# Hybrid attention layer on 8 cores: the two row halves of the index score are exchanged and added on VectorE instead of being summed by a TensorE product

## The edit

TensorE's product of `both` with `weighed` goes, and with it its turn in banks 0 and 1. VectorE copies `weighed`'s high half into the low half of `relu_ring` buffer 0 and the low half into the high half, and adds `weighed` and this copy into `score`. The mask term `inadm` no longer comes in with that addition but with the first weighing, and is zero in the high half, which a memset sets.

```diff
--- before.py
+++ after.py
@@ -121,7 +121,7 @@
         p.8.2 p.0.0 p.8.1 p.9.1 p.9.2 p.10.2 p.10.1 p.1.0 p.2.0 p.11.2 p.3.0 p.8.0 p.9.0 p.10.0 p.11.1 p.12.2 p.12.1
         p.4.0 p.13.2 p.13.1 p.5.0 p.14.1 p.6.0 own_sum.0 p.11.0 p.12.0 p.13.0 p.14.0 p.15.0 x_sum.0 q_idx_T.0 p.7.0
         p.15.1 cq_T.0 p.14.2 p.15.2 c_sum.0 p.16.1 p.17.1 p.16.0 p.17.0 p.18.0 kidx_T.0 p.16.2 p.17.2 rel.0 rel.1 p.19.0
-        rel.2 rel.3 p.18.1 cq_sum.0 b_kv.0 p.20.0 p.21.0 b_q.0 p.18.2 score.0 p.19.1 b_kv.1 p.19.2 b_kv.2 p.20.1 b_kv.3
+        rel.2 rel.3 p.18.1 cq_sum.0 b_kv.0 p.20.0 p.21.0 b_q.0 p.18.2 p.19.1 b_kv.1 p.19.2 b_kv.2 p.20.1 b_kv.3
         p.22.0 p.23.0 p.20.2 ka_T.0 ka_T.1 p.21.1 p.21.2 p.22.1 b_T.0 b_T.1 p.22.2 b_T.2 b_T.3 p.23.1 b_T.4 b_T.5 p.23.2
         b_q_T.0 p.32.0 ka_T.2 p.32.1 p.33.0 p.33.1 S.0 p.24.0 p.25.0 S.1 p.26.0 p.27.0 S.2 p.34.1 T.0 q_T.0 p.34.0
         p.35.0 T.1 p.36.0 p.35.1 PV.0 PV.1 p.28.0 p.29.0 p.30.0 p.31.0 T.2 p.36.1 S.3 p.37.0 p.38.0 PV.2 p.37.1 p.38.1
@@ -324,7 +324,7 @@
                 if last_part[chunk_of(c)] == index and c % KC < KC - 1:
                     n_used += 1
                     used_count[chunk_of(c)] = n_used
-            if kind in ("own_sum", "x_sum", "c_sum", "kidx_T", "q_idx_T", "cq_T", "cq_sum", "rel", "score", "b_q", "b_T",
+            if kind in ("own_sum", "x_sum", "c_sum", "kidx_T", "q_idx_T", "cq_T", "cq_sum", "rel", "b_q", "b_T",
                         "b_q_T", "ka_T", "q_T", "km_T", "S", "y"):
                 take_next(event)
             if kind == "b_kv":
@@ -779,7 +779,7 @@
                     m = index
                     wait_copied(act, ("mem", m))
 
-                    act.wait_ge(relu_used, IH // 2)
+                    act.wait_ge(relu_used, IH // 2 + 1)
                     copy(km_sq[:, m, :], kvm[:, m, 0:M_W], ACT.Square).then_inc(km_squared, 1)
                 if kind == "km_T":
                     act.wait_ge(consts_ready, 1)
@@ -943,8 +943,8 @@
                     wait_copied(dve, event)
                     if j == 0:
                         wait_copied(dve, ("cq_T", 0))
-                        nc.vector.tensor_scalar(weighed[:, :], relu_ring[:, 0, :], w_pair[:, INDEX_PAIRS[0]:INDEX_PAIRS[0] + 1], None, ALU.mult)\
-                            .then_inc(relu_used, 1)
+                        nc.vector.scalar_tensor_tensor(weighed[:, :], relu_ring[:, 0, :], w_pair[:, INDEX_PAIRS[0]:INDEX_PAIRS[0] + 1],
+                                                       inadm[:, :], ALU.mult, ALU.add).then_inc(relu_used, 1)
                     else:
                         pair = INDEX_PAIRS[j]
                         dve.wait_ge(relu_used, j)
@@ -953,16 +953,20 @@
                 if kind == "inadm":
 
                     dve.wait_ge(ndist_in, 16)
-                    then(nc.vector.tensor_scalar(inadm[:, :], ndist[:, :], MASKED_BELOW, INADMISSIBLE, ALU.is_lt, ALU.mult))
+                    nc.vector.memset(inadm[HIGH, :], 0.0)
+                    then(nc.vector.tensor_scalar(inadm[LOW, :], ndist[LOW, :], MASKED_BELOW, INADMISSIBLE, ALU.is_lt, ALU.mult))
                 if kind == "score":
-                    nc.vector.tensor_tensor(score[:, :], wait_filled(dve, event)[:, :], inadm[:, :], ALU.add)\
-                        .then_inc(free(event), 1)
+                    dve.wait_ge(relu_used, IH // 2)
+                    other = relu_ring[:, 0, :]
+                    nc.vector.tensor_copy(other[LOW, :], weighed[HIGH, :])
+                    then(nc.vector.tensor_copy(other[HIGH, :], weighed[LOW, :]))
+                    nc.vector.tensor_tensor(score[:, :], weighed[:, :], other, ALU.add).then_inc(relu_used, 1)
                 if kind == "topk":
 
                     if index:
                         dve.wait_ge(dve_own, score_steps[0])
                     else:
-                        wait_copied(dve, ("score", 0))
+                        dve.wait_ge(relu_used, IH // 2 + 1)
                     then(nc.vector.max(top8[:, :], score[:, :]))
                     score_steps[0] = mark(nc.vector.match_replace(score[:, :], top8[:, :], score[:, :], MARK))
                 if kind == "distances":
@@ -1216,10 +1220,6 @@
                     nc.tensor.matmul(bank[:, :], q_idx[:, tile(j)], kidx_hi[:, :], start=True, stop=False)
                     nc.tensor.matmul(bank[:, :], q_idx[:, tile(j)], kidx_lo[:, :], start=False, stop=True)\
                         .then_inc(filled(event), 1)
-                if kind == "score":
-                    pe.wait_ge(relu_used, IH // 2)
-                    bank = wait_free(pe, event)
-                    nc.tensor.matmul(bank[:, :], both, weighed[:, :], start=True, stop=True).then_inc(filled(event), 1)
                 if kind == "cq_sum":
                     pe.wait_ge(cq_squared, 1)
                     bank = wait_free(pe, event)
```

## The computation

```python
rel = jnp.einsum('bqhd,bkd->bqhk', qi_blk, k_idx).astype(jnp.float32)
score = jnp.einsum('bqh,bqhk->bqk', w_blk.astype(jnp.float32), jax.nn.relu(rel))
admissible = chunk[None, :] <= qchunk[:, None]
score = jnp.where(admissible[None], score, -jnp.inf)
_, idx = lax.top_k(score, topk)          # topk = 128, 8 index heads
...
k = rms_norm(k, g_k)                     # the latent branch's keys (kn, kroot, k_nat below)
```

## The kernel as it stood

| | |
|---|---|
| Time, median of 3 runs | 131.53 us (131.24 to 132.75) |
| Profiled execution, its own time | 130.38 us |
| Its span, slowest core (core 5) | 128.5 us (all cores: 126.3 to 128.5) |
| TensorE busy | 119.7 us, 93% |
| VectorE busy | 73.7 us, 57% |
| ScalarE busy | 74.8 us, 58% |
| GpSimd busy | 69.5 us, 54% |
| Chain that ended last | PE 71%, DMA 10%, POOL 7%, issue 4%, ACT 2%, DVE 2% |
| From 56 to 62 us | PE 6.00, DVE 4.80, POOL 4.65 us busy |
| From 62 to 75 us | PE 13.00, DVE 12.31, ACT 10.36, POOL 10.48 us busy |
| Granted TensorE clock, 50 to 85 us | 1.00 |

### Profiler output for the unedited kernel

The page is one execution under the profiler, slowest core; times in us unless marked ns, Lnnn a source line. Parts: engine busy times, 40 slices in busy tenths (PEclk is TensorE's granted clock), DMA queues, the critical chain, the costliest instruction groups (busy, mean ns, idle before and its releaser), DMA issues.

```text
span 128.5 us, 2182 instructions; the slowest of 8 cores (126.3 to 128.5 us)
## 1 busy us (share of the span) xinstructions
PE 119.7 (93%) x721; PEld 84.3 (66%) x721; DVE 73.7 (57%) x159; ACT 74.8 (58%) x148; POOL 69.5 (54%) x77
## 2 busy tenths in 40 slices
PE   5969999999999999999999999999995999999990
PEld 2348864688668969666987999733841467576650
DVE  1203299022207495786999899959999451635310
ACT  4329643680248963654489687954717597854300
POOL 0076995799746378448489991034335867230000
PEclk9999999999999999999999999999999999999997
DMA  3999999999999941997430535856995050989602
GB/s 85 184 260 297 276 342 278 322 294 288 315 327 317 319 195 48 310 279 279 153 84 9 173 83 159 304 145 128 278 298 228 4 163 13 319 246 319 261 0 82
DMA packets 11262, 27.18 MB, mean 212 GB/s; under 512 B 1393, under 2 KB 3825, under 8 KB 11121
## 3 DMA queue, kind: packets, MB, share of 16 engines
q1 hardware_dynamic: 10802, 26.69, 68.9%
q10 hardware_dynamic: 448, 0.34, 0.9%
HBM read 26.76 MB, written 0.26 MB: 210 GB/s over the span
## 4 chain that ended last, share of the span: by engine, by line
PE 71%; DMA 10%; POOL 7%; issue 4%; ACT 2%; DVE 2%; SPq 1%; POOLq 0%; DVEq 0%
PE bank L1095 15%; PE bank L1104 11%; PE bank L1107 10%; PE bank L1105 10%; PE bank L1071 8%; DMA xT_raw<-in_xT 5%; POOL x_acc L568 5%; DMA w_raw<-in_w 5%; POOL w_lo L562 2%; PE bank L1291 2%; PE bank L1284 2%; PE bank L1319 2%; PE bank L1189 1%; PE bank L1191 1%; PE bank L1190 1%
## 5 line engine op out<-in xcount | busy, mean ns | idle before, releaser
L562 POOL TENSOR_TENSOR w_lo<-w_raw,w_hi 128x608 fp32r<-128x608 f32 (+2 forms) x23 | 29.2, 1275 | 28.6 <-ACT w_hi L632 28.4
L1104 PE MATMUL bank<-w_hi,hT_hi 128*128 128x480 f32 (+1 forms) x64 | 24.5, 383 | 0.4 <-DVE hT_lo L835 0.2
L1107 PE MATMUL bank<-w_lo,hT_hi 128*128 128x480 f32 (+1 forms) x64 | 23.1, 361 | 1.2 <-POOL w_lo L562 1.2
L632 ACT ACTIVATE w_hi<-w_raw 128x608 fp32r<-128x608 f32 (+2 forms) x24 | 15.0, 627 | 14.7 <-DMA w_raw<-in_w 8.9
L1105 PE MATMUL bank<-w_hi,hT_lo 128*128 128x480 f32 (+1 forms) x64 | 22.9, 358 | 0.0
L1095 PE MATMUL bank<-w_raw,own_raw 128*64 128x392 f32 (+2 forms) x96 | 19.0, 516 | 2.0 <-DMA w_raw<-in_w 1.9
L835 DVE SCALAR_TENSOR_TENSOR hT_lo<-xT_raw,gain,hT_hi 128x512 fp32r<-128x512 f32 x8 | 9.3, 1172 | 18.1 <-ACT hT_hi L632 18.1
L1104 PEld LDWEIGHTS bank<-w_hi,hT_hi 128*128 128x128 f32 x64 | 12.0, 188 | 4.5 <-issue 2.2
L1107 PEld LDWEIGHTS bank<-w_lo,hT_hi 128*128 128x128 f32 x64 | 12.0, 188 | 2.9 <-POOL w_lo L562 2.0
L1095 PEld LDWEIGHTS bank<-w_raw,own_raw 128*64 128x64 f32 x96 | 6.0, 136 | 11.8 <-issue 5.4
L1105 PEld LDWEIGHTS bank<-w_hi,hT_lo 128*128 128x128 f32 x64 | 12.0, 188 | 1.1 <-issue 0.2
(11 more groups left out here) (197 smaller groups left out, 229.0 us busy)
## 6 DMA issues: line engine op xcount, KB each, us to landing
w_raw<-in_w SPq DMA_DIRECT2D x24, 512.0 KB, 9.7
w_raw<-in_w SPq DMA_DIRECT2D x8, 388.0 KB, 11.6
xT_raw<-in_xT SPq DMA_DIRECT2D x8, 256.0 KB, 8.3
w_raw<-in_w SPq DMA_DIRECT2D x8, 256.0 KB, 4.4
w_raw<-in_w SPq DMA_DIRECT2D x7, 192.0 KB, 8.4
memT_raw<-in_memT SPq DMA_DIRECT2D x1, 1024.0 KB, 8.2
mem_nat<-in_mem SPq DMA_DIRECT2D x1, 1024.0 KB, 6.3
w_raw<-in_w SPq DMA_DIRECT2D x8, 112.0 KB, 7.7
```

The lines of the kernel that those rows point to most:

```text
L562: nc.gpsimd.tensor_tensor(lo_of(c), raw_of(c), hi_of(c).bitcast(F32), ALU.subtract).then_inc(lo_pool_ready, 1)
L632: return nc.scalar.activation(dst, src, func, **kw)
L1104: nc.tensor.matmul(bank, t_hi[:, k, tile(t)], hi[:, cols], start=(k == 0), stop=False)
L1107: return closes(key, nc.tensor.matmul(bank, t_hi[:, k, tile(t)], lo[:, cols], start=False, stop=(k == KC - 1)))
```

## On the chip

Slower: a run takes 0.91% more time than it did.

The changed kernel takes 131.94 us in the median of 14 executions against 131.27 us for the kernel before, 0.7 us more. The ratio is 1.0091, with a 95% interval of 1.0048 to 1.0134: 0.6 to 1.8 us slower, 1.2 us as the middle value. The ratio leaves out executions in which the cores of one die were disturbed and those over 1.5% above the fastest of their kernel, which the medians keep.

What follows compares the result with a forecast made beforehand. The prediction took TensorE's gapless chain as the bound, with VectorE nearly full. The product's -0.86 us and about 1.0 us of waiting for k_nat summed to +0.15 us, giving 131.7 us, between 130.6 and 132.5.

Steps and rivals of the forecast that it cites:

- within 1%: Whole kernel: time within 1% of the kernel before, chance 0.86; faster or slower by over 1% had 0.07 each.
- The product's worth, 0.86 us on TensorE's chain: TensorE, gapless between score product and k_nat transposes: removing the product takes 0.86 us off the chain.
- Two copies for 0.9 us: VectorE, in the old addition's place in the queue: two 64x512 copies at 0.45 us each, 0.9 together.
- The addition keeps its 0.69: VectorE, addition at the exchange: it still takes 0.69 us, as the old one did.
- the prediction's sum: TensorE up to the k_nat transposes: -0.86 us for the product plus about 1.0 of waiting gives +0.15 us.
- VectorE's lateness reaches TensorE through GpSimd's root: VectorE about 0.7 us later delays kss, GpSimd's root and the last k_nat (72.93 to near 73.6), so TensorE waits.
- Gaps ahead of the addition swallow the dearer first weighing and the memset: VectorE before the exchange: the first weighing, dearer by about 0.26 us, and the memset fall ahead of gaps.
- TensorE carries the shift to the end, VectorE is back in step at its first idle near 86.6: After the k_nat transposes: TensorE's chain keeps the shift; VectorE's lateness ends at 86.61, where it idled 1.26 us.

## Review

### Why the prediction was right in its outcome and short in its size

The prediction was 131.7 us, 0.2 us over before, within 130.6 to 132.5, and "within 1%" as the likeliest case. Measured were 131.94 us and a ratio of 1.0091: a little slower, as forecast, but by 1.2 us (0.6 to 1.8) and not by 0.2, and the interval reaches past 1%. That 131.7 and 131.94 lie so close is in part luck: the forecast started from 131.53 us for the kernel before, which took 131.27 us beside the changed one, and the range of 1.9 us was far wider than the effect.

The main cause of the measured outcome: the change takes a product of 0.86 us out of TensorE's queue, but makes VectorE 1.4 us later, and the latent keys `k_nat`, which VectorE makes behind the exchange and TensorE must have for its transposes, come so late that TensorE stands still for 1.47 us on every core. Net, the stretch from the start of the b_q products (`uq` by `cq`, ahead of the removed product) to the start of those transposes grew from 15.92 to 16.69 us. With the rest of the change kept and only VectorE's order altered, so that those keys do not stand behind the exchange, the wait vanished and the kernel was faster than before (ratio 0.9931, interval 0.9880 to 0.9981). The same order in the kernel before brought nothing (ratio 1.0053, interval 0.9984 to 1.0123).

- **The product's worth, 0.86 us on TensorE's chain.** Right. With the exchange's two copies left out, the stretch shortened by 0.87 us and TensorE had no gap.
- **Two copies for 0.9 us.** Right: 0.42 us each, and 0.88 us from the start of the first to the start of the addition.
- **"The addition keeps its 0.69."** This is the step that failed: the addition of the two halves took 1.39 us. The old addition read one operand from PSUM and began ahead of GpSimd's subtraction. The new one reads both from SBUF and, put back by the copies, began 0.26 us after that subtraction, which reads SBUF too. With GpSimd's subtraction held back until the addition was done, the same addition took 0.69 us, TensorE's wait fell from 1.47 to 0.77 us and the stretch to 15.99 us: +0.07 us over before, where the prediction's sum was +0.15, with a wait of about 1.0. So with the addition at 0.69 the sum holds within 0.1 us, and this one collision is worth 0.70 us on TensorE's path. The Trainium skill, page "SBUF — State Buffer", section "Who interferes with whom", says that a VectorE instruction with two SBUF inputs contends with a GpSimd instruction that reads SBUF, over a pair of ports that is an exclusive lock, so that the order of issue decides which of them waits. The trace agrees: the addition came second and ended 0.55 us after the subtraction's end at 62.22, which is its own 0.69 us less 0.14, and the other such meetings of these traces keep to the same rule within 0.03 us (last section).
- **VectorE's lateness reaches TensorE through GpSimd's root.** Right in its way, and too short by the collision: GpSimd waited for `kss` (2.99 us, before 1.68), VectorE for the last root (0.46 us), TensorE for `k_nat`. Counted from the start of the b_q products, VectorE's first maximum came 1.41 us later (5.41 against 4.00 us) and the last `k_nat` 1.26 us later. The prediction had 0.7 for both. With GpSimd's subtraction held back the first maximum was 0.71 us later and the last `k_nat` 0.56 us.
- **Gaps ahead of the addition swallow the dearer first weighing and the memset.** Right. The weighing took 0.75 us instead of 0.49 and the memset 0.48 us, and yet VectorE's last instruction ahead of the exchange (before: of the addition) began 2.81 us after the b_q products in both kernels.
- **TensorE carries the shift to the end, VectorE is back in step at its first idle near 86.6.** Right. Apart from the stretch of the weight loads all later stretches agree within 0.05 us, and VectorE waited 1.16 us at 87.25.

The stretch explains 0.77 us, and the spans of the cores whose granted clock stayed over 0.99 differ by 1.0 (128.0 against 127.0). Those spans were taken on two occasions, on which the kernel before itself had medians of 131.27 and 130.80 us. The ratio's middle value is 1.2 us. The rest lies within its interval, and no run here says whether anything is in it. Lowered clocks were not clearly more frequent: 17 of 112 core spans had a mean granted clock between 0.95 and 0.99 after the change (15%), 35 of 248 before it (14%).

### What to carry to other kernels

Work taken from a full engine is a gain only up to the next thing that this engine waits for. Look there for how long ago the awaited data was ready: here it was 0.55 us ahead, and the helper that took over the work was also the one that made that data. The helper became 1.4 us later, and TensorE had been rid of only 0.86 us of work. When an instruction gets a second SBUF operand or a new start time on VectorE, lay it beside GpSimd's timeline, as its price in a quiet place can double. And before such a move is given up, see whether the helper's queue can run the awaited work first.

### What the runs showed of the hardware that was not expected

The time of a VectorE instruction with both operands in SBUF depends on what GpSimd is doing as it starts. The addition of two 128x512 tiles took 0.69 us alone and 1.39 to 1.40 us behind a subtraction on GpSimd. The scaling of `k_nat` of 128x384 took 0.55 us, but 0.88 us where GpSimd's subtraction had begun 0.56 us earlier; the 128x192 one took 0.35 us, but 1.18 us where the reordered kernel placed it in such a subtraction.

It goes the other way too. In the changed kernel with only VectorE's order altered, so that the keys come earlier (core 7), a scaling began ahead of GpSimd's subtraction and the next one behind it. VectorE's timeline, then GpSimd's:

```profile
67.14 0.55 DVE L922 TENSOR_TENSOR k_nat<-kn,kroot 128x384 f32<-128x384 f32 x1
67.60 1.18 DVE L924 TENSOR_TENSOR k_nat<-krot,kroot 128x192 f32<-128x192 f32 x1
```

```profile
67.31 1.25 POOL L562 TENSOR_TENSOR w_lo<-w_raw,w_hi 128x384 fp32r<-128x384 f32 x1
```

The subtraction, 1.00 us alone, ended 0.87 us behind the first scaling, and the second scaling, 0.35 us alone, ended 0.22 us behind the subtraction. That is one rule: the later instruction ends at the end of the earlier one plus its own time less 0.11 to 0.15 us. All meetings of a 128x384 subtraction with this addition or these scalings keep to it, in every kernel and on all eight cores (where the two start within 0.01 us of each other, it is the subtraction that ends late), as if the later one did nothing but its first 0.13 us until the earlier one was done. GpSimd's subtraction behind the second copy of the exchange keeps to it as well (1.10 to 1.11 us where it began 0.23 us before the copy's end), though a copy has only one operand.

Two kinds of instruction were not touched. In the kernel before, core 5, a maximum (one operand) ran within a subtraction and both kept their times:

```profile
61.56 0.69 DVE L966 MAX8 top<-score 128x8 f32<-128x512 f32 x1
```

```profile
61.28 1.00 POOL L562 TENSOR_TENSOR w_lo<-w_raw,w_hi 128x384 fp32r<-128x384 f32 x1
```

The old addition (60.83 to 61.52, one operand in PSUM) overlapped this subtraction by 0.24 us, and both kept theirs too; by the rule above the subtraction would have taken 1.11 us. It began first there. Of such an instruction that begins second there is one case: a pair of multiplications of 64x192 with one operand in PSUM (`y_nat`) took 0.72 us 0.44 us behind the start of a subtraction on core 0 of the kernel before, and 0.72 us again later with GpSimd idle.

GpSimd's root is less clear: it took 1.61 us while VectorE made its copies, and 1.35 to 1.36 in the kernel before and in the one without the copies, but the subtraction behind it began 3.72 us after the b_q products in each of them, and the copies took 0.42 us each beside the root.

In each of the kernels some cores had a mean granted clock near 0.987 (in the kernel before, and in the changed one with VectorE's order altered, in timed executions only and not in the profile). Where a profile holds such a core, its clock fell just after the waits for weights near 98 us. Stretches of TensorE on core 0 of the changed kernel, where the wait of 2.31 us ended at 98.43 (columns: stretch, its length, busy time of each engine, granted clock, DMA share, GB/s):

```profile
97.00:99.00 2.00, 0.57 (x2) 0.29 (x4) 1.90 (x5) 1.10 (x3) 0.44 (x2) 0.81 0.29 119
99.00:101.00 2.00, 2.00 (x6) 0.42 (x4) 1.79 (x3) 0.00 (x0) 1.53 (x3) 0.50 0.01 4
101.00:103.00 2.00, 2.00 (x11) 1.03 (x8) 0.00 (x0) 0.42 (x1) 0.66 (x1) 0.83 0.00 0
103.00:105.00 2.00, 2.00 (x9) 1.28 (x8) 0.83 (x4) 1.97 (x3) 0.00 (x0) 1.00 0.41 33
```

The granted clock of 99 to 101 us is 0.50, the lower of the two levels (1.2 GHz instead of 2.4), and it is back at 1.00 after 103. Core 1, which waited 1.08 and 0.20 us there instead of 2.31 in one piece, kept 0.998 over its span. One piece is not needed, though: with GpSimd's subtraction held back, core 1 waited 1.27 and 0.79 us and fell to 0.50 too (99 to 101 us), while core 2 of the kernel before waited 1.84 and 0.21 us and stayed at 1.00. Core spans of the changed kernel with such a clock took 129.9 us in the median against 128.0, and as the slowest core is the one that counts, 17 of them among 112 are enough to set the time of most executions: 11 of 14 had at least one. The 1.47 us of waiting for `k_nat` at 74 us lowered no clock: the cores 2, 4, 5 and 7 had it and a clock of 1.000 over the span.
